# Norm sums kept as one number per token, with root and reciprocal on two columns and a spread by TensorE

## What was changed

It acts on 14 norm halves: the post-norms r = 0, 1, 2 and the layer norms m = 0, 1, 2, two halves each; post-norm r = 3 stays as it was. The sum's operands change places: the squares (128 features x 128 tokens) are the stationary matrix and one column of the mean matrix moves, so the sum comes out with tokens on the partitions, one column for each 128 tokens. Root and reciprocal then work on two columns for the half, into `stat`. Two products of the reciprocals (broadcast along the free axis) with the identity bring one value per token to all partitions, in the same bank of PSUM as before, and VectorE waits for them before it scales. `pe_spread` stands at fixed places in TensorE's order: in the tail of a stage for s = 0 (after 4 of the 8 blocks of a panel), and for s = 1 within the next stage's first half, or right after the sum.

```diff
+SD_COL, RS_COL = 12, 13
+SPREAD_AT = 4
...
                     for k in range(KC):
+                        inside(s, q, k)
                         for w, xx in ((0, 0), (0, 1), (1, 0)):
...
+        def pe_columns(s, x, first, last):
+
+            for t in range(2):
+                at = HT * s + t
+                mm = nc.tensor.matmul(ps[6 + s][:, at:at + 1], x[:, t * P:(t + 1) * P], mean_w[:, 0:1],
+                                      start=first and t == 0, stop=last and t == 1)
+            return mm
+
+        def pe_spread(pe, name, n, s):
+
+            pe.wait_ge(sem(name + "_rc"), n + 1)
+            for t in range(2):
+                at = HT * s + t * P
+                mm = nc.tensor.matmul(ps[6 + s][:, at:at + P],
+                                      stat[:, RS_COL, 2 * s + t:2 * s + t + 1].to_broadcast([P, P]), ident,
+                                      start=True, stop=True)
+            mm.then_inc(sem(name + "_rs"), 1)
+
+        def act_sd_columns(act, s, bias):
+            return nc.scalar.activation(stat[:, SD_COL, 2 * s:2 * s + 2], ps[6 + s][:, HT * s:HT * s + 2], ACT.Sqrt, bias=bias)
+
+        def dve_rs_columns(dve, s):
+            return nc.vector.reciprocal(stat[:, RS_COL, 2 * s:2 * s + 2], stat[:, SD_COL, 2 * s:2 * s + 2])
+
         def pe_post(pe, r, s):
...
+            elif r < 3:
+                pe.wait_ge(sem("post_part"), POST_PART[r] + (5 + s + 1 if r == 2 else 4 + 3 * s + 3))
+                pe_columns(s, part[:, half(s)], True, False)
+                pe.wait_ge(sem("post_sq"), 8 * r + (6 + s + 1 if r == 2 else 4 + 2 * s + 2))
+                mm = pe_columns(s, xf[:, 3, half(s)], False, True)
...
         def dve_post_rs(dve, chain, r, s):
             dve.wait_ge(sem("post_sd"), 2 * r + s + 1)
-            chain(nc.vector.reciprocal(ps[6 + s][:, half(s)], ps[6 + s][:, half(s)]))
+            if r < 3:
+                dve_rs_columns(dve, s).then_inc(sem("post_rc"), 1)
+                dve.wait_ge(sem("post_rs"), 2 * r + s + 1)
+            else:
+                chain(nc.vector.reciprocal(ps[6 + s][:, half(s)], ps[6 + s][:, half(s)]))
...
-                mm = nc.tensor.matmul(ps[6 + s][:, half(s)], mean_w, squares[:, k], start=k == 0, stop=k == KC - 1)
+                mm = pe_columns(s, squares[:, k], k == 0, k == KC - 1)
...
         def dve_var_rs(dve, chain, m, s):
             dve.wait_ge(sem("var_sd"), 2 * m + s + 1)
-            chain(nc.vector.reciprocal(ps[6 + s][:, half(s)], ps[6 + s][:, half(s)]))
+            dve_rs_columns(dve, s).then_inc(sem("var_rc"), 1)
+            dve.wait_ge(sem("var_rs"), 2 * m + s + 1)
...
+                def inside(s, q, k):
+                    if (s, q, k) == (1, 1, SPREAD_AT):
+                        pe_spread(pe, "post", 2 * r, 0)
+
                 def quad(s, k):
                     if s == 0 and k == 2:
                         pe_post(pe, r, 1)
-
-                return tail, quad
-
-            pe_ffn(pe, "ffn0", pre_ready("ffn0"), sums(0)[1], 1, sums(1)[0])
+                    if s == 0 and k == 3:
+                        pe_spread(pe, "post", 2 * r + 1, 1)
+
+                return tail, quad, inside
+
+            pe_ffn(pe, "ffn0", pre_ready("ffn0"), sums(0)[1], 1, sums(1)[0], sums(1)[2])
...
             pe_mean(pe, 0, 0, h, lambda k: (sem("h_ready"), 48 + k + 1))
             pe_var(pe, 0, 0, lnsq)
+            pe_spread(pe, "var", 0, 0)
             pe_post(pe, 3, 1)
 
             def quad0(s, k):
                 if s == 0 and k == 7:
                     pe_mean(pe, 0, 1, h, lambda i: (sem("h_ready"), 48 + KC + i + 1))
                     pe_var(pe, 0, 1, lnsq)
+                    pe_spread(pe, "var", 1, 1)
...
+                def inside(s, q, k):
+                    if (s, q, k) == (1, 3, SPREAD_AT):
+                        pe_spread(pe, "var", 2 * m, 0)
+
                 def quad(s, k):
...
                     if s == 0 and k == 5:
                         pe_var(pe, m, 1, xfh)
-
-                return tail, quad
...
+                    if s == 0 and k == 6:
+                        pe_spread(pe, "var", 2 * m + 1, 1)
+
+                return tail, quad, inside
...
             pe_var(pe, 2, 1, xfh)
+            pe_spread(pe, "var", 5, 1)
```

More of the change, by code:

```diff
@@ L415, in tail_base, with pe_tail @@
             return BASE[name] + dict(STAGES)[name] - 4, TAIL_AT[name]
-        def pe_tail(pe, name, operand, after):
+        def pe_tail(pe, name, operand, after, inside=lambda s, q, k: None):
             n0, _ = tail_base(name)
@@ L523, in pe_post @@
                 pe.wait_ge(sem("post_part"), 5 * s + 5)
-                nc.tensor.matmul(ps[6 + s][:, half(s)], mean_w, part[:, half(s)], start=True, stop=False)
+                pe_columns(s, part[:, half(s)], True, False)
                 pe.wait_ge(sem("post_sq"), 4 * s + 4)
-                nc.tensor.matmul(ps[6 + s][:, half(s)], mean_w, xf[:, 3, 0:HT], start=False, stop=False)
-                mm = nc.tensor.matmul(ps[6 + s][:, half(s)], mean_w, xf[:, 3, HT:T], start=False, stop=True)
+                pe_columns(s, xf[:, 3, 0:HT], False, False)
+                mm = pe_columns(s, xf[:, 3, HT:T], False, True)
+            elif r < 3:
+                pe.wait_ge(sem("post_part"), POST_PART[r] + (5 + s + 1 if r == 2 else 4 + 3 * s + 3))
+                pe_columns(s, part[:, half(s)], True, False)
+                pe.wait_ge(sem("post_sq"), 8 * r + (6 + s + 1 if r == 2 else 4 + 2 * s + 2))
+                mm = pe_columns(s, xf[:, 3, half(s)], False, True)
             else:
@@ L536, in act_post_sd @@
             act.wait_ge(sem("post_summed"), 2 * r + s + 1)
-            nc.scalar.activation(ps[6 + s][:, half(s)], ps[6 + s][:, half(s)], ACT.Sqrt,
-                                 bias=con_col("eps6") if r in (0, 2) else 0.0).then_inc(sem("post_sd"), 1)
+            if r < 3:
+                act_sd_columns(act, s, con_col("eps6") if r in (0, 2) else 0.0).then_inc(sem("post_sd"), 1)
+            else:
+                nc.scalar.activation(ps[6 + s][:, half(s)], ps[6 + s][:, half(s)], ACT.Sqrt).then_inc(sem("post_sd"), 1)
         def dve_post_rs(dve, chain, r, s):
             dve.wait_ge(sem("post_sd"), 2 * r + s + 1)
-            chain(nc.vector.reciprocal(ps[6 + s][:, half(s)], ps[6 + s][:, half(s)]))
+            if r < 3:
+                dve_rs_columns(dve, s).then_inc(sem("post_rc"), 1)
+                dve.wait_ge(sem("post_rs"), 2 * r + s + 1)
+            else:
+                chain(nc.vector.reciprocal(ps[6 + s][:, half(s)], ps[6 + s][:, half(s)]))
         def dve_post_scale(dve, r, s, k, g):
@@ L697, in act_var_sd @@
             act.wait_ge(sem("var_summed"), 2 * m + s + 1)
-            nc.scalar.activation(ps[6 + s][:, half(s)], ps[6 + s][:, half(s)], ACT.Sqrt, bias=con_col("eps5"))\
-                .then_inc(sem("var_sd"), 1)
+            act_sd_columns(act, s, con_col("eps5")).then_inc(sem("var_sd"), 1)
         def dve_var_rs(dve, chain, m, s):
             dve.wait_ge(sem("var_sd"), 2 * m + s + 1)
-            chain(nc.vector.reciprocal(ps[6 + s][:, half(s)], ps[6 + s][:, half(s)]))
+            dve_rs_columns(dve, s).then_inc(sem("var_rc"), 1)
+            dve.wait_ge(sem("var_rs"), 2 * m + s + 1)
         def dve_norm(dve, m, s, k, g):
@@ L725, in build, with pe_ffn @@
         FFNS = ("ffn0", "ffn1", "ffn2")
-        def pe_ffn(pe, s, ready, after, squares=None, tail=None):
+        def pe_ffn(pe, s, ready, after, squares=None, tail=None, inside=lambda s, q, k: None):
             base = BASE[s]
@@ L753, in pe_ffn @@
                 pe_panel(pe, base + 6 * KC + j, xa if j < KC else xb, (sem("ff_lo"), u0 + 3 * KC) if j == KC else None)
-            pe_tail(pe, s, xb, tail)
+            pe_tail(pe, s, xb, tail, inside)
         def act_ffn(act, s, bias=None, r=None, squares=None):
@@ L1476, in _ @@
                             pe.wait_ge(sem("nsa_lo"), k + 1)
+                        if (s, j, k) == (1, 1, SPREAD_AT):
+                            pe_spread(pe, "post", 0, 0)
                         for w, xx in ((0, 0), (0, 1), (1, 0)):
@@ L1594, in _ @@
                     for k in range(KC):
+                        if (s, q, k) == (1, 1, SPREAD_AT):
+                            pe_spread(pe, "post", 4, 0)
                         for w, xx in ((0, 0), (0, 1), (1, 0)):
@@ L1679, in quad @@
                         pe_var(pe, m, 1, xfh)
-                return tail, quad
-            tail, quad = pe_ln(1, "mix2_out", h)
-            pe_tail(pe, "mix2_out", xs, tail)
-            pe_ffn(pe, "ffn2", ln_ready(1), quad, None, pe_ln(2, "ffn2", acc)[0])
+                    if s == 0 and k == 6:
+                        pe_spread(pe, "var", 2 * m + 1, 1)
+                return tail, quad, inside
+            tail, quad, inside = pe_ln(1, "mix2_out", h)
+            pe_tail(pe, "mix2_out", xs, tail, inside)
+            tail2, _, inside2 = pe_ln(2, "ffn2", acc)
+            pe_ffn(pe, "ffn2", ln_ready(1), quad, None, tail2, inside2)
```

(1 more changed line is left out.)

## The program it belongs to

```python
def _rms_norm(x, g):
    xf = x.astype(jnp.float32)
    y = xf * lax.rsqrt(jnp.mean(xf * xf, axis=-1, keepdims=True) + NORM_EPS)
    return (y * g).astype(x.dtype)

def layer_norm(x, g, b):
    xf = x.astype(jnp.float32)
    mu = jnp.mean(xf, axis=-1, keepdims=True)
    xc = xf - mu
    var = jnp.mean(xc * xc, axis=-1, keepdims=True)
    y = xc * lax.rsqrt(var + LN_EPS) * g.astype(jnp.float32) + b.astype(jnp.float32)
    return y.astype(x.dtype)

for layer in range(DEPTH):                                  # DEPTH = 2
    ...
    h = h + _rms_norm(m, norm_g[layer, 1])
    f = _squared_relu_mlp(_rms_norm(h, norm_g[layer, 2]), ffn_w1[layer], ffn_w2[layer])
    h = h + _rms_norm(f, norm_g[layer, 3])
...
h = layer_norm(x, ln0_g, ln0_b)
...
    h = layer_norm(DEEPNORM_ALPHA * h + attn_out, ln1_g[l], ln1_b[l])
    ...
    h = layer_norm(DEEPNORM_ALPHA * h + ffn_out, ln2_g[l], ln2_b[l])
```

## Baseline

| | before |
|---|---|
| time, median of 3 | 2130.14 us (2127.7 to 2130.79) |
| profiled execution: its time, its span | 2130.97 us, 2129.2 us |
| busy: PE, PEld | 2069.8 us (97%), 1741.1 us (82%) |
| busy: DVE, ACT, POOL | 1080.5 us (51%), 820.5 us (39%), 184.2 us (9%) |
| chain that ended last | PE 88%, DVE 8%, ACT 2%, issue 1% |
| granted TensorE clock, mean | 0.995 |

### Its profile

How to read it: one execution, slowest core, us unless ns; L and a number is a source line. 1 busy time by engine, 2 the same in 40 slices (tenths; PEclk the granted TensorE clock), 3 DMA queues, 4 the chain that set the end, 5 groups by cost and what they waited for, 6 DMA issues and landing times.

```text
span 2129.2 us, 29674 instructions
## 1 busy us (share of the span) xinstructions
PE 2069.8 (97%) x11580; PEld 1741.1 (82%) x11580; DVE 1080.5 (51%) x1718; ACT 820.5 (39%) x1389; POOL 184.2 (9%) x160
## 2 busy tenths in 40 slices
PE   6999899999999999999999999899999999999997
PEld 5887688888888788889888888787888898888887
DVE  5557658344444636526443433647643645344344
ACT  5424555232233424324332322535554436233232
POOL 3001000200002001210200001321000111000000
PEclk9999999999999999999999999999999999999999
DMA  5222003322322332232323222232112322332321
GB/s 180 81 80 80 11 21 96 102 96 93 99 89 80 110 96 82 89 98 71 109 89 99 99 89 79 84 109 76 41 61 70 94 71 94 99 99 89 100 87 40
DMA packets 51907, 182.73 MB, mean 86 GB/s; under 512 B 5856, under 2 KB 8048, under 8 KB 51792
## 3 DMA queue, kind: packets, MB, share of 16 engines
q1 hardware_dynamic: 49968, 173.26, 25.9%
q0 software_dynamic: 1824, 7.85, 1.1%
HBM read 178.99 MB, written 2.10 MB: 85 GB/s over the span
## 4 chain that ended last, share of the span: by engine, by line
PE 88%; DVE 8%; ACT 2%; issue 1%; DMA 0%; POOL 0%; SPq 0%; ACTq 0%; DVEq 0%
PE ps L351 58%; PE ps L933 5%; PE ps L428 4%; PE ps L1583 3%; PE ps L1505 3%; PE ps L460 2%; PE ps L878 2%; PE ps L916 2%; PE ps L895 2%; DVE ring L325 1%; PE ps L693 1%; DVE acc L545 1%; DVE h L550 1%; PE ps L1359 1%; DVE xa L559 1%
## 5 line engine op out<-in xcount | busy, mean ns | idle before, releaser
L351 PE MATMUL ps<-xa,ring 128*128 128x512 f32 x3192 | 737.0, 391 | 0.0
L351 PEld LDWEIGHTS ps<-xa,ring 128*128 128x128 f32 x3192 | 596.9, 188 | 126.7 <-issue 3.2
L318 ACT ACTIVATE ring<-raw 128x1024 fp32r<-128x1024 f32 x321 | 337.7, 1054 | 491.4 <-PE ps L351 392.5
L325 DVE TENSOR_TENSOR ring<-raw,ring 128x1024 fp32r<-128x1024 f32 x321 | 410.7, 1282 | 210.6 <-ACT ring L318 210.1
L351 PE MATMUL ps<-xb,ring 128*128 128x512 f32 x2208 | 502.6, 389 | 0.0
L351 PEld LDWEIGHTS ps<-xb,ring 128*128 128x128 f32 x2208 | 414.4, 188 | 86.1
L813 DVE TENSOR_TENSOR ffsq<-relu 128x512 f32<-128x512 f32 x96 | 66.4, 691 | 181.7 <-ACT relu L772 181.6
L830 DVE TENSOR_TENSOR acc<-acc,ps 128x512 f32<-128x512 f32 x68 | 46.8, 688 | 196.9 <-PE ps L351 196.9
L460 PE MATMUL ps<-xa,ring 128*128 128x256 f32 x768 | 98.9, 288 | 10.8 <-DVE ring L325 3.5
L772 ACT ACTIVATE relu<-ps 128x512 f32<-128x512 f32 x64 | 38.1, 596 | 183.0 <-PE ps L351 182.8
L933 PE MATMUL ps<-xa,ring 128*128 128x512 f32 x432 | 108.0, 400 | 0.0
(11 more groups left out here) (326 smaller groups left out, 2077.2 us busy)
## 6 DMA issues: line engine op xcount, KB each, us to landing
raw<-in_stream SPq DMA_DIRECT2D x321, 512.0 KB, 3.5
t<-in_rpb POOLq DMA_DIRECT2D x8, 448.0 KB, 4.7
h<-in_x SPq DMA_DIRECT2D x8, 256.0 KB, 8.7
c_w<-in_cmp_w POOLq DMA_DIRECT2D x4, 512.0 KB, 4.5
out_y<-h SPq DMA_DIRECT2D x16, 128.0 KB, 1.9
cons<-in_con SPq DMA_DIRECT2D x1, 610.0 KB, 3.8
wst<-in_w_s POOLq DMA_DIRECT2D x1, 512.0 KB, 5.6
bs<-in_b_s POOLq DMA_DIRECT2D x1, 512.0 KB, 6.3
```

Source lines behind the costliest of these rows:

```text
L318: nc.scalar.activation(ring[:, m % RING, 0], raw[:, m % RING], ACT.Copy).then_inc(hi_done, 1)
L325: nc.vector.tensor_tensor(ring[:, m % RING, 1], raw[:, m % RING], ring[:, m % RING, 0].bitcast(F32), ALU.subtract).then_inc(lo_done, 1)
L351: mm = nc.tensor.matmul(bank[:, :], ring[:, n % RING, w, k * P:(k + 1) * P], operand[:, k, xx], start=(start and i == 0 and w == 0 and xx ...
```

## A guess before measuring

The prediction took TensorE to bound the kernel (97% of the span, 88% of the chain of waits). Its terms, 5.2 + 0.5 - 2.8, gave about +3 us: 2133.0 us, range 2126.0 to 2139.0.

## Measured

New time over old: 1.0073, so slower.

| | before | after |
|---|---|---|
| time, median | 2130.47 us (2127.70 to 2131.14, 4 runs) | 2145.23 us (2144.03 to 2145.92, 4 runs) |
| ratio after / before | | 1.0073, 95% interval 1.0061 to 1.0085 |
| span of the profiled execution | 2129.2 us | 2143.4 us |
| mean granted TensorE clock | 0.995 | 0.987 |

The account below looks back on a forecast made before the run.

Parts of the forecast that it names:

- stops of TensorE at the RMS norms: Second-half spreads wait for VectorE's reciprocal: +1.7 to +3.5 us at two boundaries before an FFN, 0 to +1 before SGU.
- gains at the layer norms: Layer norms: about -1.3 us at the first, 0 at the second, -1.5 at the last, whose second half ends the kernel.
- the column sums were counted as neutral: At the changed norms, the sums with one moving column were taken to cost nothing more than before.
- The gain in latency that was forecast: Each norm half: reciprocal from 1.77 to about 0.18 us, less added spread matmuls and two hops; about 1.1 us gained.
- The strongest way to the other side: TensorE's stops are absorbed by waits it had anyway; half of the naive 15 us arrives, 2123 us; faster had 0.15.
- a naive gain of 15 us: About 1.1 us at each of fourteen norm halves, where nothing else waits; not expected to be collected everywhere.

## Looking back

### Why the prediction was wrong

The kernel became 14.8 us slower (2145.23 us). The prediction was 2133 us, 3 us slower, with 2139 us as its upper bound. It had the direction and one of the two causes: +5.7 us for stops of TensorE at the RMS norms, and -2.8 us for gains at the layer norms. Measured by stretches of the trace, these were +6.6 us and +7.6 us.

**The main cause.** Two things lose the time, and each was taken away alone. The larger one is TensorE's clock at the layer norms. In each of their six sums TensorE takes 32 records, each with a weight load of its own and one moving column. At the second layer norm it is busy without a gap, and yet its granted clock falls from 1.00 to 0.50 (1.2 GHz) right behind them; at the first layer norm it falls within them. The work that follows runs slowly: 12 products take 2.32 us instead of 1.43. With all 128 columns moved in the same sums the clock stayed at 1.00 and the kernel took 2134.89 us, 10.3 us less. The smaller one is a stop. At the RMS norms' boundaries TensorE stands still in front of the second half's spread, for 4.00 us at the first one, because VectorE reaches that reciprocal late. With these spreads behind block 7 of the next stage instead of block 3 the kernel took 2138.81 us, 6.4 us less. With both it took 2128.63 us, 0.9996 of before (0.9986 to 1.0005), so on balance the two make the loss.

**The step that failed: the column sums were counted as neutral.** The prediction gave the turned sums no price. They are neutral in their own time only where the clock holds to their end (3.47 us for a half of the second layer norm, before and after). What they do to the clock, under themselves and under what stands behind them, was not priced; the clock was thought of only for stretches in which TensorE stands still. So the layer norms were put at -2.8 us and measured +7.6 us in the trace, although TensorE's idle time there fell by 6.5 us. The Trainium skill's page "TensorE: Matmul & The Clock Gate" (section "What's actually happening") says that the clock gate goes by how busy TensorE has been recently. By that rule, read as the profile's busy time, the clock should have stayed up, since the windows have PE busy through the whole sum (3.40 of 3.40 us); the measurement decides, and busy time of one-column products did not hold it.

**What was right at the layer norms.** The gain in latency that was forecast is real once the clock holds: with the 128-column sums the layer norms stood 3.9 us below before, against the -2.8 us forecast. With the layer norms put back into the old form and the RMS norms left as changed, the kernel took 2138.98 us. By the medians the column form thus gains 4.1 us there when its sums are wide, and loses 6.3 us when they are one column.

**The stop at the RMS norms was forecast, and its size came out.** The prediction said that TensorE would stop for the second half's spread, that about 3 us of its work would move behind the wait, and that the clock might halve: +1.7 to +3.5 us at each of the two boundaries before an FFN, 0 to +1 at the one before the SGU stage. Measured were +3.8 and +3.0 us, and -0.2 us at the SGU stage. The two parts mixed differently than the sum had them: at the first boundary 2.9 of the 3.8 us are busy time, most of it from the lower clock, while at the third the clock stayed at 1.00 and 2.5 of the 3.0 us are idle time. That the sum agrees so well with the measured 6.6 us is partly luck.

**The strongest way to the other side came in part.** It said that the stops would be absorbed by waits that TensorE had anyway, so that half of a naive gain of 15 us would arrive. Waits were in fact absorbed: TensorE's waits for its operand and its weights at the norms were 11.6 us before and 0.7 us after, against 13.5 us of new waits for the reciprocals. So the whole kernel's idle time did not grow, and yet it became slower, by the lower clock above all. The naive sum was itself too large, since it counted fourteen norm halves where there are twelve. Even with both losses taken away no gain over the kernel before could be measured: of the 19 us that VectorE's reciprocals lost, some 4 us at the layer norms are seen again in a trace, and 1.9 us go back at the third RMS boundary, where the late spread holds up VectorE.

### What to carry to other kernels

Before a sum is turned so that the data is stationary and one column moves, look at what runs behind it: the price may be the clock of the next products and not the time of the sum. Compare one column with many before settling on one: here a record took 0.108 us with one column and 0.112 us with 128, and the wide form was worth 10 us. And when a step moves from one engine's order into another's, find the instant at which the engine that feeds it reaches its part in its own order: a wait of an engine that runs ahead must stand behind the work that it could do meanwhile. It must not stand later than that, either: the spread moved behind block 7 took the stop away and made VectorE wait 2.99 us at one of the three boundaries.

### What the runs showed of the hardware that was not expected

- The granted clock fell from 1.00 to 0.50 with PE busy in every microsecond: 3.4 us of one-column fp32 records (0.108 us each) were followed by 0.81, 0.50 and 0.58 in the next windows. The same 32 weight loads with 128 moving columns (0.112 us each) left it at 1.00.
- A stop of TensorE is not followed by a lower clock each time. After the full change the stop of 4.00 us at the first post-norm was followed by 0.50, and that of 3.62 us at the second by 0.56 over the next 2 us. At the third, where PE stood still for 3.38 us in front of the spread, the clock stayed at 1.00:

```profile
990.00:992.00 2.00, 0.05 (x1) 0.05 (x1) 1.68 (x5) 0.51 (x1) 0.00 (x0) 1.00 0.75 180
992.00:996.00 4.00, 4.00 (x34) 4.00 (x35) 3.20 (x8) 1.25 (x3) 0.00 (x0) 1.00 0.27 109
```

What makes the stops differ stays open.
